# The third sum of input blocks by GpSimd during the plain items, the other three by VectorE ahead of the first seven-product block

### What does this kernel compute?

```python
D_MODEL = 1024; SEQ = 256; DEC_SEQ = 512; D_FF = 2816

def swiglu(x, w_gate, w_up, w_down):
    return (jax.nn.silu(x @ w_gate) * (x @ w_up)) @ w_down

def encoder_layer(x, ffn1, mix_pre_g, mixer_fn, mixer_params, mix_post_g, ffn2):
    pre1, wg1, wu1, wd1, post1 = ffn1
    x = x + FFN_RESIDUAL_WEIGHT * rms_norm(swiglu(rms_norm(x, pre1), wg1, wu1, wd1), post1)
    x = x + rms_norm(mixer_fn(rms_norm(x, mix_pre_g), *mixer_params), mix_post_g)
    ...
    return x + FFN_RESIDUAL_WEIGHT * rms_norm(swiglu(rms_norm(x, pre2), wg2, wu2, wd2), post2)
```

### What does the change do?

The four steps of S3 leave VectorE: GpSimd makes h, l and s once the last tile is turned (in the middle of item 3) and p after item 4, behind a rounding copy by ScalarE. VectorE keeps the ten steps of S1, S2 and S4, and none stands in the mixed block any more: three come after item 1, three after item 3, three after item 4, one after item 5. For the last plain item (item 7), the last three operations of its take (`take_rest`) move behind the copies of the mixed block's products (0, 0) and (0, 1). The diff, without the new semaphores and the dispatch:

```diff
@@ -223,12 +223,9 @@
 
 PAIR_OUT = ((2, 2, 0, 1), (4, 5, 1, 0), (5, 6, 0, 0), (6, 7, 1, 1))
 
-SUM_STEPS = [(1, "h"), (1, "l"), (1, "s"), (3, "h"), (3, "l"), (3, "s"), (2, "h"), (1, "p"), (2, "s"), (3, "p"),
-             (4, "h"), (2, "p"), (4, "s"), (4, "p")]
-
-SUMS_BEHIND = {2: (0,), 3: (2, 3, 4), 4: (5, 6, 7, 8), 5: (9,), 6: (10,)}
-SUMS_BEHIND_MIX = {(2, 2): (11,), (4, 1): (12,), (5, 2): (13,)}
-SUMS_READY = {i: SUM_STEPS.index((i, "p")) + 1 for i in range(1, 5)}
+SUM_STEPS = [(1, "h"), (1, "l"), (1, "s"), (2, "h"), (1, "p"), (2, "s"), (4, "h"), (2, "p"), (4, "s"), (4, "p")]
+SUMS_BEHIND = {1: (0, 1, 2), 3: (3, 4, 5), 4: (6, 7, 8), 5: (9,)}
+SUMS_READY = {i: SUM_STEPS.index((i, "p")) + 1 for i in (1, 2, 4)}
 
 
 THREE_PARTS = (1, 1, 0)
...
@@ -386,11 +383,11 @@
                 s.add(1.37, "mix", b, n, i, t, d)
                 if t == 2:
                     s.free(u, "out", d + 1)
+                if n == 0 and (i, t) == (0, 1):
+                    s.add(0, "take_rest", b, PLAIN - 1, 1, s.q[b, PLAIN - 1, 1])
                 for part in MIX_SUMS_BEHIND.get((i, t), ()):
                     if n > 0 or part in (4, 5):
                         s.add(0, "mix_sum", b, c0 + 2, part)
-                for k in SUMS_BEHIND_MIX.get((i, t), ()) if n == 0 else ():
-                    s.add(0, "block_sum", b, k)
                 s.weights()
 
     def last_down(b):
...
@@ -546,7 +543,7 @@
             if SUBS[b] == "conv" and i == 1:
                 middle = [("turn", b, 4), ("up_middle", b, c, half, s.q[b, c, half]), ("turn", b, 5)]
             if SUBS[b] == "ffn" and i == 3:
-                middle = [("turn", b, 5)] + [("spill", b, 5)] * (b > 0) + [("block_sum", b, 1)]
+                middle = [("turn", b, 5)] + [("spill", b, 5)] * (b > 0) + [("third_sum", b, 0)]
             up(b, c, half, middle)
             s.add(0, "take" if SUBS[b] == "ffn" else "glu", b, c, half, s.q[b, c, half])
             if i == 0 and b > 0:
...
@@ -558,6 +555,8 @@
                     turn(b, i + 2)
                 for k in SUMS_BEHIND.get(i, ()):
                     s.add(0, "block_sum", b, k)
+                if i == 4:
+                    s.add(0, "third_sum", b, 1)
 
     for b, kind in enumerate(SUBS):
         s.out_start.append(len(s.d))
...
@@ -1194,6 +1194,20 @@
                     for i in (1, 2):
                         pool.wait_ge(w_loaded[SLOT[u + i]], 16 * LOADS[u + i])
                     pool.tensor_tensor(t3, b22, t3, ALU.subtract).then_inc(mix_t, 1)
+                elif kind == "third_sum":
+                    b, part = at
+                    f = FFNS.index(b)
+                    if part == 0:
+                        pool.wait_ge(turn_done, 2 * norm_no(b, TILES - 1) + 2)
+                        if f > 0:
+                            pool.wait_ge(spilled, 16 * TILES * f)
+                    else:
+                        pool.wait_ge(third_hi, f + 1)
+                    for n, name in enumerate("p" if part else "hls"):
+                        if f + part + n > 0:
+                            pool.wait_ge(third_step, 4 * f + 3 * part + n)
+                        out, one, two, op = sum_parts(b, 3, name)
+                        pool.tensor_tensor(out, one, two, op).then_inc(third_step, 1)
                 elif kind == "gain":
                     b, t = at
 
...
@@ -1287,7 +1301,9 @@
                         pe.wait_ge(mix_lo, 7 * mix_no(b, c) + 2)
                 pe.wait_ge(w_split, SPLITS[u + (0, 2, 2, 2, 2, 3, 3)[i]])
                 if a[0] == "S":
-                    pe.wait_ge(sum_step, len(SUM_STEPS) * FFNS.index(b) + SUMS_READY[int(a[1])])
+                    f = FFNS.index(b)
+                    pe.wait_ge(*((third_step, 4 * f + 4) if a == "S3" else
+                                 (sum_step, len(SUM_STEPS) * f + SUMS_READY[int(a[1])])))
 
                 if i < 3 and g == 0 and c == block_start(c) and block_start(c - 1) in MIXED:
                     last = FFN_BLOCKS.index((block_start(c - 1), 4))
...
@@ -1684,6 +1700,11 @@
                     act.wait_ge(sum_step, len(SUM_STEPS) * FFNS.index(b) + n + 1)
                     act.activation(sums[i][:, 0], raw_sums[i][:, 1], ACT.Copy).then_inc(sum_hi, 1)
 
+            def third_sum(b, part):
+                if part == 1:
+                    act.wait_ge(third_step, 4 * FFNS.index(b) + 3)
+                    act.activation(sums[3][:, 0], raw_sums[3][:, 1], ACT.Copy).then_inc(third_hi, 1)
+
             def spill(b, t):
                 act.wait_ge(xn_ready, norm_no(b, t) + 1)
                 act.dma_start(x_kept[toks(t), :], x[:, t, :]).then_inc(spilled, 16)
...
@@ -1938,7 +1961,6 @@
 
             def take(b, c, half, q):
                 f, e, up_ps, p11 = FFNS.index(b), c // 2, ps[:, 2 * (q % 2) + 1, 0:HALF], ps[:, 6, 0:HALF]
-                hi = 7 * mix_no(b, c) + 2 * e
                 dve.wait_ge(act_done, q + 1)
                 dve.tensor_tensor(up_ps, act_out[:, q % 2, 0:HALF], up_ps, ALU.mult).then_inc(prod_done, 1)
                 if half == 0:
...
@@ -1956,13 +1978,19 @@
                     dve.tensor_tensor(mix["A22"][:, 1, e, :], up_ps, mix["A22"][:, 0, e, :].bitcast(F32), ALU.subtract)
                     dve.wait_ge(up_done, q)
                     dve.tensor_tensor(up_ps, up_ps, raw_s3[:, e, :], ALU.subtract).then_inc(first_raw, 1)
-                    dve.wait_ge(mix_hi, hi + 1)
-                    dve.tensor_tensor(mix["S2"][:, 1, e, :], up_ps, mix["S2"][:, 0, e, :].bitcast(F32), ALU.subtract
-                                      ).then_inc(mix_lo, 1)
-                    dve.wait_ge(mix_hi, hi + 2)
-                    dve.tensor_tensor(mix["S1"][:, 1, e, :], p11, mix["S1"][:, 0, e, :].bitcast(F32), ALU.subtract
-                                      ).then_inc(mix_lo, 1)
-                    dve.tensor_tensor(ps[:, 4 + e, 0:HALF], raw_a12[e], up_ps, ALU.subtract).then_inc(up_done, 1)
+                    if c < PLAIN - 1:
+                        take_rest(b, c, half, q)
+
+            def take_rest(b, c, half, q):
+                e, up_ps, p11 = c // 2, ps[:, 2 * (q % 2) + 1, 0:HALF], ps[:, 6, 0:HALF]
+                hi = 7 * mix_no(b, c) + 2 * e
+                dve.wait_ge(mix_hi, hi + 1)
+                dve.tensor_tensor(mix["S2"][:, 1, e, :], up_ps, mix["S2"][:, 0, e, :].bitcast(F32), ALU.subtract
+                                  ).then_inc(mix_lo, 1)
+                dve.wait_ge(mix_hi, hi + 2)
+                dve.tensor_tensor(mix["S1"][:, 1, e, :], p11, mix["S1"][:, 0, e, :].bitcast(F32), ALU.subtract
+                                  ).then_inc(mix_lo, 1)
+                dve.tensor_tensor(ps[:, 4 + e, 0:HALF], raw_a12[e], up_ps, ALU.subtract).then_inc(up_done, 1)
 
             def mixed_low(b, c, o):
 
...
@@ -2103,12 +2131,13 @@
                 if (i, part) == (4, "h"):
 
                     dve.wait_ge(up_full, work.q[b, PLAIN - 1, 0] + 1)
-                if (i, part) == (3, "h") and f > 0:
+                    dve.wait_ge(third_step, 4 * f + 2)
+                if (i, part) == (2, "h") and f > 0:
                     dve.wait_ge(spilled, 16 * TILES * f)
                 if n > 0:
                     dve.wait_ge(sum_step, len(SUM_STEPS) * f + n)
                 if part == "p":
-                    dve.wait_ge(sum_hi, 4 * f + [k for k, p in SUM_STEPS if p == "s"].index(i) + 1)
+                    dve.wait_ge(sum_hi, 3 * f + [k for k, p in SUM_STEPS if p == "s"].index(i) + 1)
                 out, one, two, op = sum_parts(b, i, part)
                 dve.tensor_tensor(out, one, two, op).then_inc(sum_step, 1)
 
```

More of the change, by code:

```diff
@@ L834, in trunk @@
             "pair_full", "pair_first", "pair_sum", "gate_done", "pair_prod", "pair_hi", "pair_done"))
+        third_step, third_hi = sem("third_step"), sem("third_hi")
         sum_step, sum_hi, w_sum, spilled = (sem(n) for n in ("sum_step", "sum_hi", "w_sum", "spilled"))
@@ L1836, in _ @@
                     mix_sum(*at)
+                elif kind == "third_sum":
+                    third_sum(*at)
                 elif kind == "block_sum":
@@ L2403, in _ @@
                     take(*at)
+                elif kind == "take_rest":
+                    take_rest(*at)
                 elif kind == "pair":
```

### What did one profiled run look like?

The page is one execution under the profiler, slowest core; times in us unless marked ns, Lnnn a source line. Parts: engine busy times, 40 slices in busy tenths (PEclk is TensorE's granted clock), DMA queues, the critical chain, the costliest instruction groups (busy, mean ns, idle before and its releaser), DMA issues.

```text
span 2659.3 us, 37380 instructions
## 1 busy us (share of the span) xinstructions
PE 2600.5 (98%) x14188; PEld 2424.2 (91%) x14188; DVE 1590.8 (60%) x2914; ACT 1045.4 (39%) x1732; POOL 1860.3 (70%) x964
## 2 busy tenths in 40 slices
PE   8999999999999999999999999999999999999998
PEld 8899999899979899999898999998899798999997
DVE  5745545679867545554765545547766577455455
ACT  4333433444343333343442433344344343334333
POOL 2779999668442979999548899984211337799995
PEclk9999999999999999999999999999999999999999
DMA  3222322322312222232321222342001222223223
GB/s 122 80 79 80 104 72 96 119 90 100 122 56 96 71 77 82 89 95 96 135 95 56 90 85 76 100 143 75 17 17 33 72 80 80 77 82 104 72 88 127
DMA packets 66562, 227.83 MB, mean 86 GB/s; under 512 B 8528, under 2 KB 12112, under 8 KB 66384
## 3 DMA queue, kind: packets, MB, share of 16 engines
q1 hardware_dynamic: 58992, 202.73, 23.4%
q10 hardware_dynamic: 7392, 22.71, 2.3%
HBM read 210.39 MB, written 12.58 MB: 84 GB/s over the span
## 4 chain that ended last, share of the span: by engine, by line
PE 86%; DVE 8%; issue 2%; POOL 2%; ACT 1%; DMA 0%; SPq 0%; DVEq 0%; POOLq 0%; ACTq 0%
PE ps L1236 28%; PE ps L1238 28%; PE ps L1237 28%; POOL pacc L1223 1%; DVE y L2120 1%; DVE x L2131 1%; POOL w_lo L1164 1%; PE ps L1383 1%; PE ps L1397 1%; PE ps L1540 1%; DVE y L2137 1%; DVE pair L1919 1%; PE ps L1244 0%; DVE xn L2184 0%; SPq L1038 0%
## 5 line engine op out<-in xcount | busy, mean ns | idle before, releaser
L1164 POOL TENSOR_TENSOR w_lo<-w_stage,w_hi 128x1024 fp32r<-128x1024 f32 (+1 forms) x503 | 1141.6, 2298 | 410.9 <-ACT w_hi L1606 401.6
L1236 PE MATMUL ps<-xn,w_hi 128*128 128x384 f32 x1920 | 644.3, 336 | 6.1 <-DVE y L2096 3.9
L1237 PE MATMUL ps<-xn,w_hi 128*128 128x384 f32 x1920 | 642.4, 335 | 0.0
L1238 PE MATMUL ps<-xn,w_lo 128*128 128x384 f32 x1920 | 641.9, 334 | 0.0
L1606 ACT ACTIVATE w_hi<-w_stage 128x1024 fp32r<-128x1024 f32 (+1 forms) x503 | 484.2, 990 | 372.0 <-POOL w_stage L1175 146.8
L1236 PEld LDWEIGHTS ps<-xn,w_hi 128*128 128x128 f32 x1920 | 360.7, 188 | 10.3 <-issue 9.7
L1237 PEld LDWEIGHTS ps<-xn,w_hi 128*128 128x128 f32 x1920 | 360.6, 188 | 0.7
L1238 PEld LDWEIGHTS ps<-xn,w_lo 128*128 128x128 f32 x1920 | 360.6, 188 | 0.0
L1236 PE MATMUL ps<-sum,w_hi 128*128 128x384 f32 x864 | 289.0, 335 | 6.0 <-POOL w_lo L1164 6.0
L1237 PE MATMUL ps<-sum,w_hi 128*128 128x384 f32 x864 | 288.9, 334 | 0.0
L1238 PE MATMUL ps<-sum,w_lo 128*128 128x384 f32 x864 | 288.9, 334 | 0.0
(11 more groups left out here) (268 smaller groups left out, 4968.8 us busy)
## 6 DMA issues: line engine op xcount, KB each, us to landing
w_stage<-weights SPq DMA_DIRECT2D x343, 512.0 KB, 3.6
x_kept<-x ACTq DMA_DIRECT2D x18, 512.0 KB, 2.6
x<-x_kept ACTq DMA_DIRECT2D x18, 512.0 KB, 7.7
g_pre<-rows SPq DMA_DIRECT2D x7, 512.0 KB, 4.7
spread_w<-spread_in SPq DMA_DIRECT2D x6, 576.0 KB, 5.7
late_spread_w<-spread_in SPq DMA_DIRECT2D x6, 576.0 KB, 6.1
x<-x_in SPq DMA_DIRECT2D x6, 512.0 KB, 8.2
g_post<-rows SPq DMA_DIRECT2D x6, 512.0 KB, 4.5
```

The lines of the kernel that those rows point to most:

```text
L1164: pool.tensor_tensor(w_lo[:, s, 0:n], w_stage[:, s, 0:n], w_hi[:, s, 0:n].bitcast(F32), ALU.subtract).then_inc(w_split, 1)
L1236: pe.matmul(out, a[0], m[0], start=start, stop=False, skip_group_check=chained)
L1237: pe.matmul(out, a[0], m[1], start=False, stop=False, skip_group_check=chained)
L1238: return pe.matmul(out, a[1], m[0], start=False, stop=stop, skip_group_check=chained)
```

### How long did it take before?

| | before |
|---|---|
| time, median of 3 (lowest to highest) | 2661.62 us (2660.93 to 2662.38) |
| the profiled execution's own time | 2661.06 us |
| its span | 2659.3 us |
| TensorE matmul busy (PE) | 2600.5 us, 98% |
| VectorE busy (DVE) | 1590.8 us, 60% |
| ScalarE busy (ACT) | 1045.4 us, 39% |
| GpSimd busy (POOL) | 1860.3 us, 70% |
| granted TensorE clock, mean | 0.996 |
| a block-sum step on VectorE, 128x1536 (L2113) | 1.75 us least, 3.36 us longest |
| a ScalarE copy of 1024 columns (L1606), mean | 990 ns |

### What was predicted before the run?

TensorE is busy 98% of the span, so the change can only remove or add waits of TensorE. 17 us saved less 9 us of new waits gives 8 us less, near 2654 us, 8 in 10 between 2644 and 2665.

### What happened to the run time?

Change in run time: +1.6%.

The kernel became slower: 2703.63 us (median of 5, 2702.09 to 2704.28) against 2660.93 us, a ratio of 1.0159 (95% interval 1.0144 to 1.0173), 42.7 us more. The prediction had said 2654 us.

What follows compares the result with a forecast made beforehand.

Steps and rivals of the forecast that it cites:

- about 9 us of new waits: TensorE: 1.5 to 2 us of new wait per feed-forward part at item 7, some more at the first mixed product.
- The saving: TensorE's waits at the mixed products' copies and GpSimd's low parts: most of 17.1 us can go.
- the 11.1 us of waits for the mixed products' copies: 7 TensorE waits, from copies starting behind item 7's take and a 3.34 us sum step ahead of other copies.
- the 6.0 us for GpSimd's low parts: 4 TensorE waits, one per feed-forward part; GpSimd gains a few us before the first seven-product block, enough for its 1.5 us.
- a gain of its own: Last feed-forward part: mixed-product copies start about 2 us sooner, at 2222.2, once the end of item 7's take moves away.
- ScalarE's extra copy of S3: ScalarE's extra rounding copy, behind that of S4 and ahead of item 5's silu, takes about 1.5 us.
- The wait behind item 5's take: TensorE at item 7 waits for the end of item 5's take: 1.5 to 2 us of new wait per part.
- GpSimd's four steps fit into its idle time: GpSimd's 32.78 us hole holds four steps of about 3.6 us, but they slow VectorE's sums between items 3 and 5.
- The strongest way to the other side: Takes of items 2 and 5 delayed 4 us or more each; TensorE loses some 6 us per part; about 2669 us.

### Why was the prediction wrong?

The main cause of the slowdown of 42.7 us is two new long waits of TensorE in each of the four feed-forward parts, 4.6 and 4.8 us, both made by where the sum steps now stand, and the half clock behind each of them. In sums: 41.5 us of new waits less 17.1 us of old ones, and 16.0 us more of busy time. Moving S1's rounding copy behind item 2 gave 26.1 us back; cutting two of GpSimd's steps of S3 to 8 columns gave 30.7 us back; both together gave 2645.49 us, below the 2660.88 of before. The prediction's forecast was 8 us less, near 2654 us, and it failed at the price of the new order: about 9 us of new waits, with no term for ScalarE's queue ahead of item 3, too small a one for item 5's take, and none for the clock.

1. *The saving was right in the main.* The prediction added the 11.1 us of waits for the mixed products' copies and the 6.0 us for GpSimd's low parts and said that most of it can go. Both vanished from where they stood, and with the two new causes removed the kernel was 15.4 us faster than before. That kernel left two of GpSimd's four steps of S3 all but out, though; that a kernel with all four steps can keep this saving is not shown. One detail was wrong: the prediction gave the moved part of item 7's take a gain of its own, about 2 us in each part. Put alone into the kernel before, it brought none (2663.19 against 2660.88 us). The sum steps that still stood in the mixed block made TensorE wait 2.3 us at its end in each part, and over the whole kernel the half clock behind those waits cost more (6.8 us of busy time) than the shortened waits saved (3.9 us). What taking the sum steps out of the mixed block is worth alone was not measured.

2. *A whole term was missing: S1's copy on ScalarE ahead of item 3's weights.* The prediction listed what the new order does to VectorE, and ScalarE's extra copy of S3, but it put nothing for the steps of S1 that move forward to item 1, whose copy now stands in ScalarE's queue ahead of item 3's weights. At S1's copy ScalarE idled 6.16 us until VectorE's third step had ended, and behind it stood the rounding of item 3's last weight unit. TensorE waited 4.6 us at item 3 (18.2 us in 4 parts). When that copy alone was moved behind item 2, this wait vanished and the time fell to 2677.53 us. The page "PSUM — Partial Sum Buffer" of the Trainium skill, section "Engine vs sequencer instructions", says that the queues of ScalarE, VectorE and GpSimd are strictly first in, first out; this trace agrees, with a ready weight unit held for 6.16 us behind a copy that was not.

3. *The wait behind item 5's take was named but too small: 1.5 to 2 us expected, 4.8 measured, and 1.2 to 1.7 us more at item 6 in three of the four parts.* The prediction said that GpSimd's four steps fit into its idle time and slow VectorE's sums, and put no price on the slowing. But the two engines do not work on these steps side by side; they take turns. GpSimd's h, l and s and VectorE's three steps behind item 3 ran from 2223.00 to 2238.08, 15.1 us, where alone they would add up to about 15.6 (an estimate: three of 3.4 to 3.5 and three of 1.76): nearly nothing overlapped. Six steps of 1.76 us on VectorE alone would be about 10.6 us, an estimate too, so the handing over made this stretch longer and not shorter. VectorE's three needed 11.98 us in place of 5.3, so ScalarE's copy of S2, the take of item 4, S4's steps, ScalarE's copies of S4 and S3 and the take of item 5 were all late. With GpSimd's l and s cut to 8 columns the three steps took 5.34 us, the waits at items 6 and 7 vanished, and the time was 2672.91 us. The page "SBUF — State Buffer" of the Trainium skill, section "Who interferes with whom", says that a VectorE instruction with two SBUF inputs contends with a GpSimd instruction that reads SBUF, and that the contention is an exclusive lock; this case agrees, with the 8-column GpSimd operation that lasted 1.71 us, until a VectorE step ended.

4. *The clock was not in the sum.* Behind both long waits the granted clock fell to 0.50, the 1.2 GHz level, for about 3.4 and 5.3 us in the last part: matmuls started 0.32 us apart in place of 0.17. TensorE's busy time rose by 16.0 us for the same instructions, nearly two fifths of the whole loss. With S1's copy moved it fell again to 2606.8 us, and with GpSimd's two steps cut to 2605.2 us. Shorter waits did this at some places and not at others: in the kernel before one of 1.89 us was followed by the lower level and one of 1.87 us was not, and the wait of 1.70 us at item 6 was not either (the clock stood at 1.00 from 2239 to 2248). So a wait of 4.6 us cost more than its length.

5. *The strongest way to the other side, about 2669 us, named ScalarE's queue and the shared slowdown, which delay the takes of items 2 and 5.* It had the engines right and item 5's take too, but the take of item 2 was not what starved TensorE, the weights in the same queue were not thought of, and the time came out 35 us above it.

### What carries over to other kernels?

An engine's idle time is free only if what moves into it neither stands in an in-order queue ahead of something urgent nor excludes another engine: before moving a step, list for each engine what stands behind it in the queue and when that is needed, not only when the step itself is. GpSimd's and VectorE's sum steps, which both read two operands from SBUF, added their times here (15.1 us for six steps), so handing a step to the other engine beside more of the same gained nothing. And where TensorE is nearly always busy, price a new wait of some 5 us with the slow-clock stretch behind it, read from rows at the lower level; read the clock also behind waits of 2 us, where it ate a saving of 3.9 us.

### What was new of the hardware?

The exclusion is that of whole instructions and not of volume: a GpSimd operation of 8 columns lasted 1.71 us beside a VectorE step of 1.76 us, and a VectorE step of 1.76 us lasted 4.95 behind a GpSimd step of 3.4. A wait of TensorE of 4.64 or 4.79 us was followed by about 3.4 or 5.3 us at a granted clock of 0.50, although the engine had been busy before it and had work behind it; in the kernel before with only the rest of item 7's take moved, four waits of 2.26 to 2.30 us were followed by such stretches too.
